# Cache gathers that cast into eight bf16 buffers, router logits with stationary weights, four x buffers and two rows of b_ada

## The diff under test

- Gathers of the cache write bf16 directly, into eight buffers; the VectorE casts are gone, and TensorE waits for the gather itself. Seven gathers are issued ahead.
- x has four buffers instead of three, b_ada two rows instead of one; the order on the SyncE queue changes with them.
- The logits of blocks 12 to 15 use the router weights as the stationary operand, as blocks 0 to 11 did, with one transpose each and one more round of the loop.
- In the experts the third gather of rows is issued ahead of the second to fourth weight loads.

```diff
-        bac = A1[:, 26624:27648].bitcast(F32)
+        bac = [A1[:, c:c + 1024].bitcast(F32) for c in (22528, 26624)]
...
-        xbuf = [i % 3 for i in range(32)] + [0]
+        xbuf = [i % 4 for i in range(31)] + [0, 1]
...
-        gt_b = [W3[:, 4096 + i * 2048:4096 + (i + 1) * 2048].rearrange("p (r d) -> p r d", r=4) for i in range(2)]
+        gt_b = [A2[:, 8192 + i * 2048:8192 + (i + 1) * 2048].rearrange("p (r d) -> p r d", r=4) for i in range(6)]
+        gt_b += [W3[:, 4096 + i * 2048:4096 + (i + 1) * 2048].rearrange("p (r d) -> p r d", r=4) for i in range(2)]
-        gt_f = [A2[:, 8192 + i * 4096:8192 + (i + 1) * 4096].bitcast(F32) for i in range(3)]
...
-                            pe.wait_ge(*v_cast.at(kgroup(s, k)))
+                            pe.wait_ge(*d_gt[kgroup(s, k) % 8].at(kgroup(s, k)))
...
+                    elif t < 16:
+                        mm = pe.matmul(bank[0:20, 0:128], wrt[:, dk, :], h2T4[:, dk, o:o + 128], start=(dk == 0), stop=(dk == 7))
                     else:
                         mm = pe.matmul(bank[0:rows, 0:20], h2T4[:, dk, o:o + rows], wrt[:, dk, :], start=(dk == 0), stop=(dk == 7))
...
+                else:
+                    mm = pe.transpose(bank[:, 0:20], lgT1[0:20, (t - 12) * 128:(t - 11) * 128], idf[0:20, 0:20])
...
-            def cast(n):
-                if n < 128:
-                    dve.wait_ge(*d_gt[n % 3].at(n))
...
-                    dve.tensor_copy(gt_b[n % 2], gt_f[n % 3].rearrange("p (r d) -> p r d", r=4)).then_inc(*v_cast.inc(n))
...
-                    if n >= 3:
-                        pool.wait_ge(*v_cast.at(n - 3))
-                    pool.indirect_dma_start(out=gt_f[n % 3], out_offset=None, in_=table,
-                                            in_offset=bass.IndirectOffsetOnAxis(ap=idx[:, col:col + 1], axis=0)).then_inc(*d_gt[n % 3].inc(n))
+                    if n >= 8:
+                        s, G = (n - 8) // 32, (n - 8) % 32
+                        pool.wait_ge(*p_s.at(('kt', s, G * 2 + 1) if G < 16 else ('pv', s, (G - 16) * 4 + 2)))
+                    pool.indirect_dma_start(out=gt_b[n % 8].rearrange("p r d -> p (r d)"), out_offset=None, in_=table,
+                                            in_offset=bass.IndirectOffsetOnAxis(ap=idx[:, col:col + 1], axis=0)).then_inc(*d_gt[n % 8].inc(n))
...
-                        pages(kgroup(s, k) + 4)
+                        pages(kgroup(s, k) + 7)
...
-            load_x(0)
-            load_x(1)
+            for i in range(3):
+                load_x(i)
             for i in range(1, 4):
                 load_w(i)
-            load_x(2)
             load_x(3)
...
-                if i >= 3:
-                    sp.wait_ge(*v_st.at(('xn', i - 3 if i < 32 else 30)))
+                if i >= 4:
+                    sp.wait_ge(*v_st.at(('xn', i - 4 if i < 31 else i - 3)))
...
             def b_ada_row(n):
-                if n:
-                    sp.wait_ge(*banks.gone(('ada', n - 1)))
-                sp.dma_start(out=bac[0:5, :], in_=b_ada[:, n * 512:(n + 1) * 512].to_broadcast([5, 512])).then_inc(*d_bac.inc(n))
+                if n > 11:
+                    return
+                sp.wait_ge(*banks.gone(('ada', n - 2 if n > 5 else 3)))
+                sp.dma_start(out=bac[n % 2][0:5, :], in_=b_ada[:, n * 512:(n + 1) * 512].to_broadcast([5, 512])).then_inc(*d_bac[n % 2].inc(n))
```

More of the change, by code:

```diff
@@ L248, in build_program @@
         x4 = [t[:].rearrange("p (a c) -> p a c", a=4) for t in xt]
-        x4.append(A1[:, 16384:32768].bitcast(F32).rearrange("p (a c) -> p a c", a=4)[:, :, 1792:2048])
+        x4 += [A1[:, 16384:32768].bitcast(F32).rearrange("p (a c) -> p a c", a=4)[:, :, c:c + 256] for c in (1792, 1536)]
         bac4 = A1[0:5, 12288:16384].bitcast(F32)
@@ L279, in build_program @@
         gtmp = sq[:].bitcast(F32)
-        xbuf = [i % 3 for i in range(32)] + [0]
+        xbuf = [i % 4 for i in range(31)] + [0, 1]
         nsvs = [t[:].rearrange("p (h t) -> p h t", h=4) for t in (nsq, SMB)]
         bNorm = pb[7]
-        gsgB, bsgB = xt[1][0:32, 0:512], xt[1][0:32, 512:1024]
+        gsgB, bsgB = xt[0][0:32, 0:512], xt[0][0:32, 512:1024]
         SVs = [xn[1 + s // 2][0:8, (s % 2) * 512:(s % 2 + 1) * 512] for s in range(4)]
@@ L333, in build_program @@
         lgT = A1[:, 28672:29696].bitcast(F32)
+        lgT1 = A1[:, 29696:30720].bitcast(F32)
         WO = KT[:, :, 2048:4096].rearrange("p h (k n) -> p h k n", k=2)
@@ L415, in build_program @@
                       [st.enter_context(nc.semaphore("bank%d_read" % i)) for i in range(8)], pb)
-        d_boot, d_bac, d_small, d_mods = [dsig(n) for n in ("boot_in", "b_ada_in", "small_in", "mod_kept")]
-        d_xt = [dsig("x_%d_in" % i) for i in range(3)]
+        d_boot, d_small, d_mods = [dsig(n) for n in ("boot_in", "small_in", "mod_kept")]
+        d_bac = [dsig("b_ada%d_in" % i) for i in range(2)]
+        d_xt = [dsig("x_%d_in" % i) for i in range(4)]
         d_wach = [dsig("w_ada%d_in" % i) for i in range(4)]
@@ L429, in build_program @@
         p_sc, a_p, v_b, p_av, v_ep, g_pow = [sig(n) for n in ("pe_scores", "act_probs", "dve_biased", "pe_values", "dve_rows", "pool_rsqrt")]
-        d_sc, d_gt = dsig("sample_consts_in"), [dsig("cache%d_in" % i) for i in range(3)]
+        d_sc, d_gt = dsig("sample_consts_in"), [dsig("cache%d_in" % i) for i in range(8)]
         p_s, a_s, v_s, g_s = [sig(n) for n in ("pe_sample", "act_sample", "dve_sample", "pool_sample")]
-        v_cast = sig("dve_cache_cast")
         d_wo, d_sh, d_shs, d_rc = [dsig(n) for n in ("w_o_in", "shift_in", "sample_shift_in", "router_consts_in")]
@@ L672, in sample @@
                     if k < 32:
-                        gb = gt_b[kgroup(s, k) % 2]
+                        gb = gt_b[kgroup(s, k) % 8]
                         if k % 2 == 0:
-                            pe.wait_ge(*v_cast.at(kgroup(s, k)))
+                            pe.wait_ge(*d_gt[kgroup(s, k) % 8].at(kgroup(s, k)))
                         if k >= 2 and k % 2 == 0:
@@ L712, in sample @@
                     if k % 4 == 0:
-                        pe.wait_ge(*v_cast.at(vgroup(s, k)))
+                        pe.wait_ge(*d_gt[vgroup(s, k) % 8].at(vgroup(s, k)))
                     if k == 0:
@@ L719, in sample @@
                         pv = A2[:, o:o + 64]
-                        pe.matmul(bS[0:64, :], pv, gt_b[vgroup(s, k) % 2][:, t % 4, :], start=(t == 0), stop=False)
+                        pe.matmul(bS[0:64, :], pv, gt_b[vgroup(s, k) % 8][:, t % 4, :], start=(t == 0), stop=False)
                         mm = pe.matmul(bK[0:64, 0:1], pv, onesb[:, 0:1], start=(t == 0), stop=False)
@@ L795, in lgturn @@
                 pe.wait_ge(*banks.gone(('lg', t)))
-                for j in range(4):
-                    mm = pe.transpose(bank[:, j * 20:(j + 1) * 20], lgT[0:20, j * 128:(j + 1) * 128], idf[0:20, 0:20])
+                if t < 12:
+                    for j in range(4):
+                        mm = pe.transpose(bank[:, j * 20:(j + 1) * 20], lgT[0:20, j * 128:(j + 1) * 128], idf[0:20, 0:20])
+                else:
+                    mm = pe.transpose(bank[:, 0:20], lgT1[0:20, (t - 12) * 128:(t - 11) * 128], idf[0:20, 0:20])
                 mm.then_inc(*banks.done(('lgT', t)))
@@ L807, in tensor @@
             ao(0)
-            for i in range(20):
+            for i in range(21):
                 if i + 1 < 17 and seq[i + 1] < 16:
@@ L812, in tensor @@
                     out(i)
-                lt = seq[i - 3] if 3 <= i else -1
+                lt = seq[i - 3] if 3 <= i < 20 else -1
                 if lt >= 12 or (lt >= 0 and lt % 4 == 3):
@@ L817, in tensor @@
                     hturn(i - 2)
-                lt = seq[i - 4] if 4 <= i < 19 else -1
-                if 0 <= lt < 12 and lt % 4 == 3:
+                lt = seq[i - 4] if 4 <= i else -1
+                if 0 <= lt < 12 and lt % 4 == 3 or 12 <= lt < 16:
                     lgturn(lt)
@@ L1140, in ada @@
                 else:
-                    row = bac[0:5, :]
-                    dve.wait_ge(*d_bac.at(n))
+                    row = bac[n % 2][0:5, :]
+                    dve.wait_ge(*d_bac[n % 2].at(n))
                 if n > 6 and (n - 1) // 2 in (3, 4):
@@ L1439, in sample @@
                 if kind == 'kq':
-                    if s == 0 and k == 0:
-                        cast(0)
                     if k < 32 and k % 2 == 0:
@@ L1444, in sample @@
                         dve.tensor_copy(KTp[0], bKv.rearrange("p (x t) -> p x t", x=8)).then_inc(*v_s.inc(('ktc', s, k)))
-                        cast(kgroup(s, k) + 1)
                     q = k - 1
@@ L1476, in sample @@
                         probs(s, k // 8 + 1)
-                    if k % 4 == 0:
-                        cast(vgroup(s, k) + 1)
                 elif kind == 'out':
@@ L1556, in logit @@
                     dve.tensor_copy(lgT[0:20, :], banks.ap(('lg', t))[0:20, :]).then_inc(*banks.out(('lg', t)))
+                elif t < 16:
```

(39 more changed lines are left out.)

## What the kernel has to compute

```python
def decoder_layer(x, c, attend, p, lam, lam_init):
    mod = (jax.nn.silu(c) @ p['w_ada'] + p['b_ada'])[:, None, :]
    sh1, sc1, g1, sh2, sc2, g2 = jnp.split(mod, N_MOD, axis=-1)
    h = rmsnorm(x) * (1 + sc1) + sh1
    m, k, v, vs = mix_tokens(h, attend, p, lam, lam_init)
    x = x + g1 * m
    h = rmsnorm(x) * (1 + sc2) + sh2
    x = x + g2 * hier_moe(h, p)
    return x, k, v, vs
...
        past_k = cache_k[page_table, l].reshape(dec_b, past, N_DA_HEADS, 2, DA_DK)
        past_v = cache_v[page_table, l].reshape(dec_b, past, N_DA_HEADS, DA_DV)
...
    lg = (hf @ p['w_rg'] + p['b_rg']).astype(jnp.float32)
    le = (hf @ p['w_re'] + p['b_re']).astype(jnp.float32).reshape(-1, N_EXPERT_GROUPS, EXPERTS_PER_GROUP)
```

## Where the time went without the edit

| | before |
|---|---|
| median time | 1963.97 us |
| profiled execution, its own time | 1961.35 us |
| its span, slowest core (5) | 1959.8 us |
| spans of all cores | 1896.7 to 1959.8 us |
| PE busy | 1270.4 us (65%) |
| DVE busy | 915.6 us (47%), of which the cache cast (L1429) 156.8 |
| ACT busy | 725.5 us (37%) |
| software DMA queue q0 | 290.76 MB, 59.7% of 16 engines' span |
| HBM | 494.89 MB read, 105.42 MB written |

### Profiler output for the unedited kernel

One profiled execution on the slowest core, in us unless ns is written; L12 is line 12 of the kernel. 1 busy time (PEld: TensorE's weight loads), 2 busy tenths in 40 slices (PEclk: granted clock), 3 DMA queues, 4 the chain that ended last, 5 costly groups with the idle time before them and its releaser, 6 DMA issues.

```text
span 1959.8 us, 30803 instructions; the slowest of 8 cores (1896.7 to 1959.8 us)
## 1 busy us (share of the span) xinstructions
PE 1270.4 (65%) x10476; PEld 744.4 (38%) x10476; DVE 915.6 (47%) x1852; ACT 725.5 (37%) x1026; POOL 344.7 (18%) x374
## 2 busy tenths in 40 slices
PE   2278775687478787786757766874327898887200
PEld 0144443454364464364435432332313444443100
DVE  0245543454455565566456676663502232222377
ACT  1233322341376475475536632431001222221233
POOL 1000000000122222322222230000011222221231
PEclk9588877898698798787868877896568999898655
DMA  9946755564597998988999773498397676777694
GB/s 158 191 104 133 149 119 80 144 135 92 174 269 229 250 263 231 266 225 221 261 241 261 206 204 107 145 154 177 77 337 210 242 220 202 223 269 247 206 319 166
DMA packets 88923, 387.37 MB, mean 198 GB/s; under 512 B 15827, under 2 KB 33952, under 8 KB 67905
## 3 DMA queue, kind: packets, MB, share of 16 engines
q0 software_dynamic: 51744, 290.76, 59.7%
q1 hardware_dynamic: 37030, 94.65, 14.4%
HBM read 494.89 MB, written 105.42 MB: 306 GB/s over the span
## 4 chain that ended last, share of the span: by engine, by line
PE 31%; DMA 30%; DVE 16%; issue 10%; ACT 7%; another core or an unknown queue 1%; SPq 1%; POOL 1%; DVEq 1%; ACTq 0%; POOLq 0%
DMA s_A<-wbscr,s_A 8%; DMA s_A<-cache_v,s_xn 5%; DMA s_A<-cache_k,s_xn 5%; PE pb L516 4%; PE pb L664 3%; PE pb L858 3%; PE pb L885 3%; PE pb L865 3%; PE pb L523 2%; DMA s_A<-w_ada 2%; DMA s_xt<-xp 2%; DMA s_A<-b_ada 2%; PE pb L683 2%; DMA s_W<-h2scr,s_A 2%; DMA x1scr<-s_W 2%
## 5 line engine op out<-in xcount | busy, mean ns | idle before, releaser
L1014 ACT ACTIVATE s_W<-pb,s_cst 128x1024 bf16<-128x1024 f32 (+1 forms) x288 | 304.6, 1066 | 191.8 <-PE pb L647 190.9
L664 PE MATMUL pb<-s_A,s_W 128*128 128x129 bf16 x2176 | 204.8, 243 | 85.9 <-DVE s_W L1386 44.9
L1429 DVE CAST s_W<-s_A 128x2048 bf16<-128x2048 f32 x128 | 156.8, 1225 | 128.4 <-DMA s_A<-cache_v,s_xn 69.2
L664 PEld LDWEIGHTS pb<-s_A,s_W 128*128 128x128 bf16 x2176 | 144.8, 107 | 161.0 <-issue 159.7
L1738 DVE TENSOR_TENSOR s_W<-s_W,pb 128x512 bf16<-128x512 f32 x48 | 33.0, 687 | 274.8 <-PE pb L865 274.8
L858 PE MATMUL pb<-s_A,s_W 128*128 128x512 bf16 x384 | 108.1, 432 | 57.6 <-DMA s_A<-wbscr,s_A 56.7
L516 PE MATMUL pb<-s_A,s_W 128*128 128x512 bf16 (+2 forms) x568 | 137.5, 400 | 2.9 <-ACT s_W L937 2.9
L647 PE MATMUL pb<-s_A 64*128 64x256 bf16 (+1 forms) x1152 | 124.2, 298 | 1.2 <-issue 1.2
L683 PE MATMUL pb<-s_idb,s_W 128*128 128x128 bf16 x1024 | 91.6, 240 | 48.2 <-DVE s_W L1429 24.4
L720 PE MATMUL pb<-s_W,s_A 128*64 128x512 bf16 x256 | 96.1, 446 | 25.3 <-DVE s_W L1429 17.5
L1836 POOL DMA_INDIRECT s_A<-cache_k,s_xn x64 | 62.2, 972 | 272.3 <-DVE s_W L1429 217.1
(11 more groups left out here) (305 smaller groups left out, 2146.0 us busy)
## 6 DMA issues: line engine op xcount, KB each, us to landing
wbscr<-w_exp POOLq DMA_DIRECT2D x64, 768.0 KB, 12.0
yscr<-s_W SPq DMA_DIRECT2D x48, 512.0 KB, 3.6
s_A<-xp SPq DMA_DIRECT2D x26, 512.0 KB, 7.0
s_A<-w_ada POOLq DMA_DIRECT2D x12, 1024.0 KB, 17.7
s_xt<-xp SPq DMA_DIRECT2D x22, 512.0 KB, 8.6
s_A<-x1scr SPq DMA_DIRECT2D x16, 512.0 KB, 7.2
yp<-s_A SPq DMA_DIRECT2D x16, 512.0 KB, 6.2
s_A<-w_in POOLq DMA_DIRECT2D x8, 640.0 KB, 65.1
```

Source lines behind the costliest of these rows:

```text
L664: mm = pe.matmul(acc[:, m * 129:(m + 1) * 129], PT[j % 4][:, m * 2 + pos, qb * 128:(qb + 1) * 128], VS[:, _pblk(u, pos), h, 0:129], start= ...
L1014: act.activation(PT[j % 4][:, :, col0:256], ps[:, :, col0:256], AF.Exp, bias=negC, scale=0.125).then_inc(*a_p.inc(j))
L1429: dve.tensor_copy(gt_b[n % 2], gt_f[n % 3].rearrange("p (r d) -> p r d", r=4)).then_inc(*v_cast.inc(n))
```

## Expected

Single transfers were taken to hold the projection, cache gathers and busy DMA engines the attention stage, weights the experts. Gains of 35, 45 and 5 us make 85: 1964 goes to about 1880 us, range 1825 to 1945.

## Measured

| | before | after |
|---|---|---|
| median of the runs made together | 1969.51 us (1961.96 to 1984.01) | 1885.39 us (1881.81 to 1896.15) |
| profiled span, slowest core | 1959.8 us (core 5) | 1880.3 us (core 2) |
| mean span of the eight cores | 1926.7 us | 1860.1 us |

A forecast was written before the change was run, and what follows sets the result against it.

The forecast's parts named there:

- 45 us for the attention stage: Attention and sample stage: 45 us gained of 146 us the chain waits for cache gathers, by casting in the transfer.
- 5 us for the experts: Experts: 5 us gained of a 38.0 us wait for h2scr rows by issuing the third gather ahead of weight loads.
- 35 us for the projection: Projection: 35 us gained of 87 us of waits for b_ada and xp, both asked for one step earlier.
- Casting costs the transfers about what copying does: Cache gathers, attention stage: a cast gather's 0.5 MB takes 3.3 us of the DMA engines, today's 1 MB 3.9 us.
- strongest rival: Attention stage: scattered casting gathers cost 5.2 us against 3.9, giving 1975 us; within 1% had 0.08, slower 0.07.
- two prices: Gather costs on the DMA engines: 3.3 us casting, from the opening 60 us of mostly casting loads, and 3.9 us copying.
- VectorE's freed time: Attention stage: the removed casts also free VectorE; no size of its own was given.
- The free transfer time: Attention and sample stage: DMA engines busy 586 of 700 us, so at most 114 us can go unless gathers become cheaper.
- 87 us: Projection: chain waits of 43 us for b_ada and 44 us for xp, of which 35 us were counted as gained.
- 2 us at most for the logits: Last logits: the change there moves the time by 2 us at most.

## Review

### Why the prediction was right, and where it was off

The forecast was 1880 us with a range of 1825 to 1945, against 1969.51 us measured for the kernel before and 1885.39 us after. The direction and the size hold. Of its terms, 45 us for the attention stage and 5 us for the experts came out near (40 and 3 to 4), and 35 us for the projection was too large. That 84 us were forecast and 84 measured is partly luck: the stages gave 67, and the rest came from a smaller spread between the cores, for which the forecast had no term.

**The main cause.** The attention stage, in which each core reads 128 gathers of 1 MB of cache beside the prompt attention, went from 660.7 to 620.6 us in the mean of the cores. With the gather part of the change alone it went to 618.2 us, and the kernel was 2.7% faster (ratio 0.9728). That gain has two halves. With four bf16 buffers, about as many gathers in flight as before, the stage took 639.7 us: 21 us come from taking VectorE out of the loop gather, cast, next gather. Eight buffers asked for seven ahead gave the other 19 us. The forecast counted 45 us for this stage, and 40 were measured.

Part of this gain shows as shorter busy time of TensorE. The whole stage on core 3, before and after (window, busy us of each engine, clock, DMA share, GB/s written):

```profile
513.00:1174.00 661.00, 491.91 (x5876) 327.34 (x5877) 380.51 (x770) 391.45 (x421) 169.37 (x178) 0.83 0.88 242
```

```profile
477.00:1092.00 615.00, 475.45 (x5879) 320.33 (x5879) 239.12 (x646) 390.21 (x421) 156.36 (x177) 0.86 1.02 152
```

In the mean of the eight cores the same matmuls kept TensorE busy for 491.2 us before, 477.1 us after and 454.6 us with the expert copies out of the stage, at a granted clock of 0.83, 0.85 and 0.90 of the full one. So 14 of the 40 us are the same matmuls done faster, and 26 are less idle time. Whether the clock rose because the waits got shorter, or helped to shorten them, no run tells apart.

**Casting costs the transfers about what copying does.** This step carried the forecast, and its strongest rival was that a cast gather costs a third more. It held. Queue q0 in 500 us of the stage on core 3 (packets, MB, share of 16 engines) before:

```profile
q0 software_dynamic: 15870, 118.79, 87.6%
```

with four casting buffers:

```profile
q0 software_dynamic: 16328, 70.82, 92.5%
```

The share times 16 x 500 us over the packets is 442 ns a packet before and 453 ns with casting gathers, at a like depth: 2.5% more, not a third. These means mix the gathers with the longer packets of the expert copies. Counted by themselves in the same two traces, the packets of the gathers took 423 ns in both (8 KB written by each before, 4 KB with the cast), 3.4 us of all 16 engines for one gather. The forecast had 3.9 us for a gather of before, and for a casting one 3.3 us (its rows give 3.2) from 60 us in which 3.83 of the 9.51 MB written were plain loads; so its conclusion holds, but its two prices were rough. With eight in flight the mean packet takes 481 ns, those of the gathers by themselves 441 ns, and the queue is full:

```profile
q0 software_dynamic: 16737, 72.71, 100.6%
```

With the expert copies out of the stage the mean is 331 ns (70.9% for 17110 packets), mostly because their packets of 2.9 us are gone; those of the gathers fell from 441 to 383 ns. So the time of a packet in these rows contains queueing and is no price of its own.

**VectorE's freed time was named as a gain, and is none.** With a reduction of about 1.2 us put back at each of the 128 places of the cast, VectorE was as busy as before and the stage still took 620.5 us. 157 us of busy time of an engine that did not set the end were worth nothing; taking it out of the handover was worth 21 us.

**The free transfer time was the ceiling, but a lower one.** The forecast said that at most 114 us of idle transfer time could go. Idle transfer time is what ended the gain: in the mean of the eight cores the DMA share of the stage rose from 0.88 to full, and the chain of waits still holds waits for gathers. But the 114 us were read from 620 to 1320 us of core 5, where the stage ends at 1175 us; the stage itself had 12% of 660.7 us free, 79 us. And only 40 us of them were gained, as the transfers of the stage filled more time than before, about 630 us instead of 581, with eight in flight. With the expert copies issued behind the stage it fell to 548.8 us. Whether the 16 DMA engines or the memory behind them are full no run here tells apart. By the Trainium skill, DMA: Bandwidth & Descriptors, section Bandwidth, each of two cores streaming from one memory domain gets about 358 GB/s; in core 3's 500 us of the changed kernel 102 gathers of 1.05 MB, 23 copies that read 1.57 MB and write 0.79 MB and 8 loads that read 0.52 MB make 330 GB/s, which leaves room for both readings. The same page, section Rules for kernel authors, says to issue a transfer early and wait for it late; the trace agrees, from 642.1 us with the gathers issued three ahead to 620.6 us with seven ahead, in the same eight buffers, until the traffic is full.

**The term that was too large: 35 us for the projection stage.** The forecast took 35 of the 87 us that the chain waits there for b_ada and x, as a second row of b_ada and a fourth x buffer let them be asked for one step earlier. The part alone was worth a start of the attention 26 us earlier (509.6 to 483.3 us) and 1.8% of the time (ratio 0.9817); in the whole change it was 22 us, and 19 to 27 us in the four variants of it. Asking earlier removed waits where the transfers had room, and not where they had little. The chain of waits of core 2 after the change, 60 to 700 us (start us, us, what):

```profile
294.03 28.67 DMA vp<-s_W
...
334.45 29.12 DMA vp<-s_W
...
379.32 22.09 DMA s_xt<-xp
```

The waits for b_ada, 43 us on core 5 before, are gone from the long pieces. From 294 to 401 us three other transfers hold the chain, 80 us together: the store of V rows, which frees a staging buffer, twice, and an x block. Before the change the long waits of this core in the same stretch were for x alone, 41 us (11.45, 8.47 and 20.76). The windows there, after the change and then, for the last two, before it:

```profile
250.00:300.00 50.00, 41.60 (x261) 24.86 (x264) 25.84 (x62) 16.32 (x31) 1.50 (x3) 0.86 0.46 99
300.00:350.00 50.00, 38.16 (x282) 26.56 (x282) 25.02 (x63) 20.21 (x38) 2.95 (x6) 0.86 0.94 146
350.00:400.00 50.00, 27.96 (x201) 17.81 (x200) 19.97 (x52) 13.31 (x26) 1.97 (x4) 0.80 0.94 155
```

```profile
300.00:350.00 50.00, 38.23 (x291) 24.99 (x292) 29.33 (x79) 21.78 (x42) 2.96 (x6) 0.90 0.75 135
350.00:400.00 50.00, 35.21 (x279) 24.00 (x279) 26.00 (x66) 19.45 (x39) 2.96 (x6) 0.90 0.73 162
```

and the issues of 290 to 400 us on that core (issues, KB each, us to landing):

```profile
wbscr<-w_exp POOLq DMA_DIRECT2D x12, 768.0 KB
s_xt<-xp SPq DMA_DIRECT2D x5, 512.0 KB, 30.6
vp<-s_W SPq DMA_DIRECT2D x6, 256.0 KB, 28.9
```

Twelve expert copies of 768 KB are issued in these 110 us, the share goes from 0.46 to 0.94, and a store of 256 KB takes 28.9 us to land. The forecast treated the waits of the stage as alike, though the longest one for x that it had, 27.1 us at 320 us on core 5, stands in this stretch. That the burst of copies is the reason is read from these rows; no run moved it.

**The experts and the last logits.** The forecast had 5 us for asking for the third block of expert rows ahead of three weight loads, and 2 us at most for the logits. The expert stage fell by 3 us (371.0 to 367.9) and the part ahead of it by 1.5 us. Both are small, but the other kernels bear them out: the five with the new order of the expert gathers took 365.5 to 369.5 us there and the three without it 371.0 to 372.8, 4.2 us apart in the mean; ahead of it the four with the new logits and the copies in place took 249.3 to 252.4 us and the three without 252.7 to 253.0, 2.0 us apart. No run has either part alone. The wait for expert rows, 38.0 us on core 5 before, was not removed but split. Core 2 after the change:

```profile
1359.91 16.82 DMA s_W<-h2scr,s_A
...
1378.65 26.79 DMA s_W<-h2scr,s_A
...
1423.09 21.22 DMA s_A<-wbscr,s_A
```

A block now arrives after 16.8 us, the one behind the weight loads after another 26.8 us, 43.6 us together, and the wait for weights that follows is there as before (24.2 us then, 21.2 us now).

**What is left over.** The stages account for 66.6 us of mean span; the slowest core gained 79.5 us in the profiled runs and the medians differ by 84.1 us, with an interval of 70 to 98 us from the ratio. The rest is a smaller spread between cores: in the profiled runs the slowest was 33 us above the mean before and 20 us after, and over the runs on record 24 to 54 us for the kernel before and 20 to 32 us for the changed one. From the end of the attention stage to the last output projection some cores take some 185 us and others 160; which ones differs from kernel to kernel, but in every profiled run at most one core of each pair 0-1, 2-3, 4-5 and 6-7 is among the longer ones. On core 2 after the change (185 us) one wait for an x block of the residual holds the chain for 37.6 us at 1230 us, with a DMA share of 1.0 there; core 3 (159 us) has no such wait in that part. The cause was not tested.

### What to carry to other kernels

When a buffer is handed from a transfer to an engine that only converts it, count the loop, not the engine's time: converting in the transfer was worth 21 us of a 661 us stage, and the 157 us of busy time it freed were worth nothing: put back on VectorE, it cost no time. Place the issue of gathers ahead in the program of the queue that issues them, past its own waits; further buffers alone gave nothing (639.7 us with four, 642.1 us with eight, both three ahead), and with the gathers seven ahead the eight gave 19 us more. Once a deeper look-ahead has filled the transfers, look for what else is on them in that stage and in bursts beside it: here copies that nobody needed yet were worth 72 us there, but moving them simply put the time elsewhere (1992.24 us).

### What the runs showed that was not expected

A GpSimd wait for an unrelated result stops the look-ahead: up to 29.8 us at one power operation, and a stage 21.5 us longer with the gathers three ahead instead of seven.

The router products of the last blocks, in f32, look cheaper in the profile after their operands were swapped, and are not: it is the clock. Core 5 before, 1360 to 1390 us, and core 2 after, 1290 to 1330 us (busy us, mean ns):

```profile
L779 PE MATMUL pb<-s_wrt,s_A 128*128 128x20 f32 x64 | 12.6, 351 | 3.6 <-ACT s_A L1071 3.6
L779 PEld LDWEIGHTS pb<-s_wrt,s_A 128*128 128x128 f32 x64 | 12.4, 296 | 4.6 <-issue 4.5
```

```profile
L780 PE MATMUL pb<-s_A,s_wrt 128*20 128x128 f32 x64 | 7.6, 272 | 3.7 <-ACT s_A L1077 3.7
L780 PEld LDWEIGHTS pb<-s_A,s_wrt 128*20 128x20 f32 x64 | 6.1, 99 | 4.9 <-issue 4.4
```

These means mix two levels of the clock. Of the four rounds of 16 products with their weight loads, core 5 did the first at the full granted clock, in 1.86 us, and the other three at half of it, in 3.57 us each; the other cores before have the same means. After the change core 2 did all four at the full clock, in 1.91 us each; core 0 did three so and one at half the clock, in 3.52 us. At the same level a round takes the same time within 3%, though a weight load of 20 f32 columns takes 100 ns where one of 128 takes 192 ns at the full clock: the loads overlap the products. Why the clock was full for more rounds after the change was not tested. The time from the attention's end to the experts fell by 1.5 to 2 us in all, with the added transposes and the extra round in it.
